# Contiguous attention scores, and turned probabilities in lots of four, three and two tiles

### What does this kernel compute?

```python
def one_block(qblk):                       # 128 queries; two maps (m) in each head
    s = jnp.einsum('bhmqd,bhmkd->bhmqk', qblk, k).astype(jnp.float32) * scale
    p = jax.nn.softmax(s, axis=-1)
    a = p[:, :, 0] - lam * p[:, :, 1]
    return jnp.einsum('bhqk,bhkd->bhqd', a.astype(v.dtype), v)
```

### Which lines change?

Three things change together. The scores of a map are laid out as 1040 contiguous columns that end at column 128 of the third bank: pieces of 400, 512 and 128 columns. No key stands twice, so the sums over doubled keys and their subtraction go. The probabilities' 9 tiles, and those of the values, are plain tiles of 128 keys (the last of 16), and they are turned in lots of 4, 3 and 2: lots 0 and 2 in bank 6, lot 1 in bank 2, columns 128 to 511, beside the last 128 columns of map 0's scores. Lot 1 waits for map 0's exponential of the turn, and the third piece of map 0's next scores waits for the low part of lot 1. In the order of work, ScalarE scales map 1 ahead of both exponentials, VectorE makes reciprocal and factor at the end of a turn, and TensorE makes lots 1 and 2 one after the other, with both later thirds of the product with the values ahead of lot 1. The pooled products and the two parts of a half product stay where they were.

```diff
+TILES = (range(0, 4), range(4, 7), range(7, NT))
+TURN_AT = ((6, 0), (2, P), (6, 0))
+SCORE0 = 2 * 512 + P - L
+PIECES = ((0, SCORE0, 512), (1, 0, 512), (2, 0, P))
...
+        def score_at(m, R):
+            return PS[0:R, 3 * m:3 * m + 3, :].rearrange("p b n -> p (b n)")[:, SCORE0:SCORE0 + L]
+
+        def turned_at(b, R):
+
+            n, (bank, at) = TILES[b], TURN_AT[b]
+            return slice(n[0], n[-1] + 1), PS[:, bank, at:at + len(n) * P].rearrange(
+                "p (n r) -> p n r", n=len(n))[:, :, 0:R]
...
                 if turn:
                     take_hi(s - 2, 0)
+                if 0 <= s - 1 < STEPS:
+                    scale_map1(s - 1)
                 if s < STEPS:
                     exps(s, 0)
                 if turn:
                     take_hi(s - 2, 1)
-                if 0 <= s - 1 < STEPS:
-                    scale_map1(s - 1)
                 if s < STEPS:
                     exps(s, 1)
...
-            def twice_counted(s):
+            def row_sums(s):
 
                 R, b = ROWS[s % NT], s % 2
                 dve.wait_ge(exp_done, 2 * s + 2)
-                for m, p in enumerate((probs_a[s % 3], probs_b[b])):
-                    twice = p[0:R, :].rearrange("p (c t) -> p c t", c=3)[:, 1:3, 0:2]
-                    done = count(dve.tensor_reduce(zs[0:R, b, 1, m:m + 1], twice, AX.XY, ALU.add))
-                return done
-
-            def row_sums(s, twice_done):
-
-                R, b = ROWS[s % NT], s % 2
-                dve.wait_ge(dve_chain, twice_done)
-                link(dve.tensor_tensor(zs[0:R, b, 2, :], zs[0:R, b, 0, :], zs[0:R, b, 1, :], ALU.subtract))
-                return count(dve.reciprocal(zs[0:R, b, 3, :], zs[0:R, b, 2, :]))
+                return count(dve.reciprocal(zs[0:R, b, 3, :], zs[0:R, b, 0, :]))
...
                 if turn:
                     take_lo(s - 2, 2)
+                if new:
+                    map1_factor(s, row_sums(s))
...
-                for c in range(3):
-                    for n in range(2):
-
-                        ins = pe.matmul(PS[0:R, 3 * m + c, 0:CHW], stk[b][:, m, n, P * q:P * q + R],
-                                        stk[b][:, m, 2, CHS * c:CHS * c + CHW], start=n == 0, stop=n == 1)
+                for n, (bank, lo, hi) in enumerate(PIECES):
+                    if m == 0 and n == 2 and s >= 3:
+                        pe.wait_ge(tr_lo, 3 * (s - 3) + 2)
+                    key = 512 * bank + lo - SCORE0
+                    for half in range(2):
+                        ins = pe.matmul(PS[0:R, 3 * m + bank, lo:hi], stk[b][:, m, half, P * q:P * q + R],
+                                        stk[b][:, m, 2, key:key + hi - lo], start=half == 0, stop=half == 1)
                 ins.then_inc(scores, 1)
...
                 if b == 0:
                     pe.wait_ge(diff_ready, s + 1)
-                if s or b:
-                    pe.wait_ge(tr_lo, 3 * s + b)
+                    if s:
+                        pe.wait_ge(tr_lo, 3 * s)
+                if b == 1:
+                    pe.wait_ge(exp_done, min(2 * (s + 2) + 1, 2 * STEPS))
+                if b == 2:
+                    pe.wait_ge(tr_lo, 3 * s + 1)
...
                 if s % 3 == 2 and s >= 5:
                     pv((s - 5) // 3, 1)
+                    pv((s - 5) // 3, 2)
                 if s in half_turns:
                     half_product(half_turns[s], (4, 5))
                 if turn:
                     transposes(s - 2, 1)
-                if s % 3 == 2 and s >= 5:
-                    pv((s - 5) // 3, 2)
+                    transposes(s - 2, 2)
                 if s in half_turns:
                     half_product(half_turns[s], (6, 7))
-                if turn:
-                    transposes(s - 2, 2)
```

More of the change, by code:

```diff
@@ L196, in block_kernel @@
         stk = [at(f"stk{i}", off, [2, 3, L], F32R) for i, off in ((0, 0), (1, 41344))]
-        probs_a = [at(f"probs_a{i}", 83200 + i * 4192, [LS]) for i in range(3)]
-        probs_b = [at(f"probs_b{i}", off, [LS]) for i, off in ((0, 83200 + 3 * 4192), (1, 197760))]
+        probs_a = [at(f"probs_a{i}", 83200 + i * 4192, [L]) for i in range(3)]
+        probs_b = [at(f"probs_b{i}", off, [L]) for i, off in ((0, 83200 + 3 * 4192), (1, 197760))]
         aT_hi = at("aT_hi", 170112, [NT, 3 * P], F32R)
@@ L755, in _ @@
                 act.wait_ge(proj_done, t + 1)
-                act.activation(v_hi[0:KEYS[t], t, :], PS[0:KEYS[t], 4 + t % 4, :], ACT.Copy).then_inc(proj_taken, 1)
+                act.activation(v_hi[0:ROWS[t], t, :], PS[0:ROWS[t], 4 + t % 4, :], ACT.Copy).then_inc(proj_taken, 1)
             cut_block_hi(0)
@@ L800, in exps @@
                 p = probs_a[s % 3] if m == 0 else probs_b[s % 2]
-                act.activation(p[0:R, :].rearrange("p (c t) -> p c t", c=3), PS[0:R, 3 * m:3 * m + 3, 0:CHW], ACT.Exp,
+                act.activation(p[0:R, :], score_at(m, R), ACT.Exp,
                                bias=nb[0:R, s % 2, m:m + 1], scale=SCALE, accum_out=zs[0:R, s % 2, 0, m:m + 1]
@@ L817, in take_hi @@
                     act.wait_ge(pv_third, s - 3 + b + 1)
-                act.activation(aT_hi[:, 3 * b:3 * b + 3, col:col + R],
-                               PS[:, 6, 0:3 * P].rearrange("p (n r) -> p n r", n=3)[:, :, 0:R], ACT.Copy).then_inc(tr_hi, 1)
+                ks, src = turned_at(b, R)
+                act.activation(aT_hi[:, ks, col:col + R], src, ACT.Copy).then_inc(tr_hi, 1)
             def take_pv(j):
@@ L1094, in _ @@
             for t in range(NT):
-                R = KEYS[t]
+                R = ROWS[t]
                 dve.wait_ge(proj_taken, t + 1)
@@ L1156, in row_max @@
                 dve.wait_ge(scores, 2 * s + m + 1)
-                return count(dve.tensor_reduce(mx[0:R, s % 2, m:m + 1], PS[0:R, 3 * m:3 * m + 3, 0:CHW], AX.XY, ALU.max))
+                return count(dve.tensor_reduce(mx[0:R, s % 2, m:m + 1], score_at(m, R), AX.X, ALU.max))
             def exp_bias(s, m, max_done):
@@ L1195, in take_lo @@
                 R, col = ROWS[s % NT], (s % 3) * P
+                ks, src = turned_at(b, R)
                 dve.wait_ge(tr_hi, 3 * s + b + 1)
-                dve.tensor_tensor(aT_lo[:, 3 * b:3 * b + 3, col:col + R],
-                                  PS[:, 6, 0:3 * P].rearrange("p (n r) -> p n r", n=3)[:, :, 0:R],
-                                  aT_hi[:, 3 * b:3 * b + 3, col:col + R].bitcast(F32), ALU.subtract).then_inc(tr_lo, 1)
+                dve.tensor_tensor(aT_lo[:, ks, col:col + R], src, aT_hi[:, ks, col:col + R].bitcast(F32),
+                                  ALU.subtract).then_inc(tr_lo, 1)
             def scale_o(j):
@@ L1211, in _ @@
                 if new:
[L1212 to L1218, removed]
+                    exp_bias(s, 0, row_max(s, 0))
                 if s == STEPS + 1:
@@ L1222, in _ @@
                     take_lo(s - 2, 0)
-                if last:
-                    map1_factor(s - 1, recip_done)
                 if new:
@@ L1413, in v_item @@
             def v_item(t):
-                R = KEYS[t]
-                toks = slice(KEY0[t], KEY0[t] + R)
-                pe.wait_ge(hT_ready, 2 * ((KEY0[t] + R - 1) // P + 1))
+                R = ROWS[t]
+                toks = slice(P * t, P * t + R)
+                pe.wait_ge(hT_ready, 2 * (t + 1))
                 if t >= 4:
@@ L1503, in transposes @@
                     pe.wait_ge(diff_ready, s + 1)
-                if s or b:
-                    pe.wait_ge(tr_lo, 3 * s + b)
[L1506 to L1511, removed]
+                    if s:
[4 more added lines that the diff above has]
+                    pe.wait_ge(tr_lo, 3 * s + 1)
+                bank, at = TURN_AT[b]
+                for n, kt in enumerate(TILES[b]):
+                    ins = pe.transpose(PS[0:ROWS[kt], bank, at + n * P:at + n * P + R],
+                                       probs_a[s % 3][0:R, P * kt:P * kt + ROWS[kt]], ident[0:R, 0:R])
                 ins.then_inc(tr_done, 1)
@@ L1523, in pv @@
                 pe.wait_ge(tr_lo, 3 * (3 * j + 2) + b + 1)
-                for kt in range(3 * b, 3 * b + 3):
-                    KR = KEYS[kt]
+                for kt in TILES[b]:
+                    KR = ROWS[kt]
                     for n, (v, a) in enumerate(((v_hi, aT_hi), (v_hi, aT_lo), (v_lo, aT_hi))):
@@ L1558, in mean_o @@
                     pe.wait_ge(ort, j)
+                if j == 2:
+                    pe.wait_ge(tr_lo, 3 * STEPS - 1)
                 pe.matmul(PS[:, o_bank(j), 0:W], dv_mean, o_sq[j % 2][:, 0:W], start=True, stop=True).then_inc(oms, 1)
```

### What did one profiled run look like?

The page is one execution under the profiler, slowest core; times in us unless marked ns, Lnnn a source line. Parts: engine busy times, 40 slices in busy tenths (PEclk is TensorE's granted clock), DMA queues, the critical chain, the costliest instruction groups (busy, mean ns, idle before and its releaser), DMA issues.

```text
span 1924.4 us, 38018 instructions
## 1 busy us (share of the span) xinstructions
PE 1771.9 (92%) x15796; PEld 1610.8 (84%) x15796; DVE 1513.2 (79%) x1583; ACT 1310.1 (68%) x1736; POOL 971.5 (50%) x579
## 2 busy tenths in 40 slices
PE   4999969999789349999999999999999999999996
PEld 4799847776545149999999999999999999999995
DVE  5128868888774678988988888888888889889883
ACT  5127767777622217777878878878878878778783
POOL 1045630000012019948659569568578587586581
PEclk8999989999889659999999999999999999999998
DMA  6012494141146339999999999999999999999993
GB/s 202 14 53 82 118 215 100 46 95 57 44 142 200 112 110 331 336 330 337 373 350 336 371 353 349 363 348 359 351 348 368 353 339 367 352 338 377 337 340 75
DMA packets 243226, 484.39 MB, mean 252 GB/s; under 512 B 9296, under 2 KB 28496, under 8 KB 242928
## 3 DMA queue, kind: packets, MB, share of 16 engines
q1 hardware_dynamic: 233968, 452.15, 66.3%
q0 software_dynamic: 9088, 29.83, 7.1%
HBM read 452.19 MB, written 29.75 MB: 250 GB/s over the span
## 4 chain that ended last, share of the span: by engine, by line
PE 64%; POOL 10%; DVE 9%; ACT 7%; issue 7%; DMA 1%; SPq 0%; ACTq 0%; DVEq 0%; POOLq 0%
PE PS L1716 14%; PE PS L1707 14%; PE PS L1710 7%; PE PS L1713 7%; POOL a_bf L682 4%; POOL act_f L681 3%; PE PS L1630 3%; PE PS L1495 3%; PE PS L1470 3%; PE PS L1549 3%; PE PS L1425 2%; POOL a_hl L689 2%; PE PS L1527 2%; ACT w_hi L937 2%; PE PS L1510 2%
## 5 line engine op out<-in xcount | busy, mean ns | idle before, releaser
L1329 DVE TENSOR_TENSOR w_lo<-raw,w_hi 128x2048 bf16<-128x2048 f32 x384 | 927.1, 2416 | 137.4 <-ACT w_hi L937 130.9
L937 ACT ACTIVATE w_hi<-raw 128x2048 fp32r<-128x2048 f32 x384 | 733.1, 1910 | 37.2 <-PE PS L1716 35.6
L681 POOL TENSOR_TENSOR act_f<-silu,up_s 128x260 f32<-128x260 f32 x128 | 204.1, 1594 | 298.4 <-issue 285.9
L1716 PE MATMUL PS<-x_hl,w_hi 128*128 128x260 f32 x2048 | 309.4, 293 | 0.0
L689 POOL TENSOR_TENSOR a_hl<-act_f,a_hl 128x260 fp32r<-128x260 f32 x128 | 287.0, 2257 | 26.4 <-ACT a_hl L960 26.4
L1707 PE MATMUL PS<-x_hl,w_hi 128*128 128x260 f32 x2048 | 291.0, 284 | 2.7 <-DVE x_hl L1365 1.2
L1707 PEld LDWEIGHTS PS<-x_hl,w_hi 128*128 128x128 f32 x2048 | 263.7, 189 | 3.9 <-DVE w_lo L1329 1.8
L1716 PEld LDWEIGHTS PS<-x_hl,w_hi 128*128 128x128 f32 x2048 | 260.6, 189 | 0.0
L682 POOL TENSOR_TENSOR a_bf<-silu,up_s 128x260 bf16<-128x260 f32 x128 | 230.8, 1803 | 0.0
L946 ACT ACTIVATE low_sum<-PS 128x260 f32<-128x260 f32 x320 | 123.3, 385 | 124.8 <-PE PS L1716 124.5
L1710 PE MATMUL PS<-x_bf,w_lo 128*128 128x130 bf16 x2048 | 164.4, 222 | 0.0
(11 more groups left out here) (198 smaller groups left out, 3034.3 us busy)
## 6 DMA issues: line engine op xcount, KB each, us to landing
raw<-in_w_gate SPq DMA_DIRECT2D x64, 2048.0 KB, 11.1
raw<-in_w_up SPq DMA_DIRECT2D x64, 2048.0 KB, 9.9
raw<-in_w_down SPq DMA_DIRECT2D x64, 2048.0 KB, 9.1
stk<-parts POOLq DMA_DIRECT2D x24, 520.0 KB, 9.5
w_raw<-in_w_in SPq DMA_DIRECT2D x12, 512.0 KB, 4.6
parts<-stage SPq DMA_DIRECT2D x16, 346.0 KB, 2.9
w_out_r<-in_w_out SPq DMA_DIRECT2D x2, 2048.0 KB, 19.2
sums<-out_half SPq DMA_DIRECT2D x16, 256.0 KB, 2.0
```

The lines of the kernel that those rows point to most:

```text
L681: pool.tensor_tensor(act_f[u][:], gate[:], up_s[u][:], ALU.mult).then_inc(a_mul, 1)
L937: act.activation(w_hi[n % CUT][:], raw[g % RAW][:, :, 256 * u:256 * u + 256], ACT.Copy).then_inc(hi_ready, 1)
L1329: dve.tensor_tensor(w_lo[n % CUT][:], raw[g % RAW][:, :, 256 * u:256 * u + 256], w_hi[n % CUT][:].bitcast(F32), ALU.subtract).then_inc(lo_ ...
L1716: ins = pe.matmul(PS[:, b + 1, 0:2 * CAP], hi[:, k, two], of_hl[:, k, :], start=False, stop=ends and k == KD - 1, skip_group_check=True)
```

### How fast was the old version?

| | |
|---|---|
| time, median of three runs | 1925.9 us (1924.78 to 1926.55) |
| the profiled execution: its time, its span | 1926.35 us, 1924.4 us |
| TensorE busy, share of the span | 1771.9 us, 92% |
| VectorE busy | 1513.2 us, 79% |
| ScalarE busy | 1310.1 us, 68% |
| scores (L1495), first and last start | 258.1 us, 513.0 us |
| row maximum of 128 rows (L1157), mean | 1237 ns |
| VectorE's wait before the difference (L1189) for the scaled map 1, 280 to 500 us | 13.0 us in 31 waits |
| ScalarE's wait for transposes (L818), 280 to 500 us | 57.0 us in 55 waits |

### What was predicted before the run?

The prediction took TensorE to bound most of the attention stage. Idle time of 23 us plus 11 for narrow pieces minus 4 gained made 30 us, moving all that follows: 1955 us, between 1932 and 1980.

### Faster or slower?

The kernel now needs 1.7% more time.

| | before | after |
|---|---|---|
| time, median of four runs each | 1925.3 us | 1957.8 us (1956.0 to 1958.2) |
| ratio, 95% interval | | 1.0172 (1.0154 to 1.0190) |
| span of the profiled execution | 1924.4 us | 1954.2 us |
| first start of the output projection after the attention | 548.98 us | 579.43 us |

The kernel became 32.5 us slower by the medians. In the two profiled executions the output projection starts 30.45 us later and the span is 29.8 us longer, so the time is lost in the attention stage and what follows moves with it.

The account below looks back on a forecast made before the run.

Parts of the forecast that it names:

- TensorE bounds the stage before, and VectorE's saving is off the path: Attention stage: TensorE is busy 20.46 of 21.00 us, so VectorE's saving of some 0.3 us a turn does not count.
- In a turn with a half product, transposes, their copy, scaling and exponential make a chain of 3.5 us, with 1.3 us of idle time on TensorE: Half-product turns: 3.5 us from first transposes to second lot, 2.2 us filled; TensorE idle some 1.3 us in each of 18.
- Nothing is lost in the turns that run two thirds of a value product instead: Turns with two thirds of a probability-value product: about 3.2 us of matmuls cover the gap, so no loss.
- Narrow score pieces cost 0.3 us a turn, 11 us in all: Scores' third piece of 128 columns: slower rate assumed, 0.3 us a turn on average, 11 us over 36 turns.
- The term of up to 0.6 us a turn: Four 128-column score pieces a turn, each 0.23 us instead of about 0.06 at the router's full float32 rate.
- The turns without half products gain 4 us: Attention turns without half products, which VectorE sets, should become 4 us faster in all.
- the main term: Half-product turns: TensorE idle some 1.3 us before the second lot of transposes in each of 18 turns, 23 us.

### Why was the prediction right about the time, and where it was not?

**The main cause.** TensorE's middle lot of transposes (lot 1 of the three in a turn) was made to wait for the turn's first exponential, and ScalarE was told to scale the other map ahead of that exponential. With these two things alone put into the kernel before (and VectorE's sums at the end of the turn, which belongs to that order), 21 turns at full clock lose 22.6 us, and the kernel takes 1970.5 us; with the whole change the 21 turns lose 22.8. The order alone costs 1.2 us there, the wait alone 10.2. The changed kernel with only the exponential put back ahead of the scaling takes 1935.5 us instead of 1957.8.

**TensorE bounds the stage before, and VectorE's saving is off the path: right.** TensorE was busy 20.46 of 21 us. The new layout and shorter VectorE work alone, with the lots of transposes and the orders of TensorE and ScalarE as before, took 1931.9 us, 6 us more than before and not less.

**In a turn with a half product, transposes, their copy, scaling and exponential make a chain of 3.5 us, with 1.3 us of idle time on TensorE: right, a little too large.** The trace has 3.47 us from the first transposes to the middle lot, and 1.13 us of idle matmul time. It is 1.13 us or little less in 15 of the 18 such turns and 0.56 to 0.65 in three, 18.5 us in all, where 23 were forecast. The Trainium skill, "PSUM — Partial Sum Buffer", section "PSUM bank collisions raise a hardware error", asks that an engine's writes and another's reads of one bank be kept apart by a semaphore even at different columns. That is why the lot must wait once it lies beside the scores; no run here tried it without the wait.

**Nothing is lost in the turns that run two thirds of a value product instead: wrong.** In most of them the middle lot's gap is covered, as forecast, but the step looked only at that gap. The scores' weight loads behind it wait 0.56 us until the lot's low part has left bank 2, and 0.20 us until the second map's exponential, which stands behind the lot's copy on ScalarE. From the first score matmul to the next turn's lot 0 it is 2.83 us (408.01 to 410.84) instead of 2.15 (392.12 to 394.27). Such a turn takes 6.80 us instead of 6.20, though 0.57 us of product work has moved out of it; with that counted it loses 1.2 us, some 9 us in the eight of them up to the 28th turn. In the three in which the product has 272 columns instead of 384, TensorE also waits 0.78 us for the exponential itself. With only the wait added to the kernel before, these turns grow by 0.4 us too, although they hold no half product.

**Narrow score pieces cost 0.3 us a turn, 11 us in all: wrong in size.** At full clock twelve score matmuls of a turn in which nothing waits take 2.05 us with pieces of 400, 512 and 128 columns, and 1.93 us with pieces of 348: 0.12 us more, and only where no other wait covers it. The term of up to 0.6 us a turn was also added up low: four pieces at 0.23 instead of 0.06 us make 0.7. The Trainium skill, "TensorE: Matmul & The Clock Gate", section "Back-to-back issue gap", has a matmul of 128 columns take about 81 ns in a stream with weight loads, where its columns over 2.4 GHz plus 2.5 ns would be 56. By that an estimate for four such pieces is 0.10 us a turn, and the trace agrees with 0.12. The layout costs something else besides: the ninth tile with 16 keys breaks the even spacing of the matmuls, 0.2 us in each value product.

**The turns without half products gain 4 us: wrong.** From the 29th to the 36th of VectorE's differences (one a turn) the kernel before takes 51.1 us and the changed one 53.2, 2.1 us more. They have the same chain and less to fill it with; TensorE waits 2.85 us for the exponential in one of them (at 542.5 us). The forecast named no row for its 4 us.

**The sum.** The forecast, 30 us, was 23 + 11 - 4. From the 2nd to the 29th difference, 27 turns that hold all half products, the changed kernel loses 29.0 us: 18.5 as idle time before the middle lot in the half-product turns, and of the remaining 10.5 some 9 in the value-product turns. The last turns lose 2.1 more. So the time was right through the main term, and partly by luck: a term that hardly shows (11) stood in for one that was missed (9), and a gain that didn't come (4) offset what the main term had too much (4.5).

**What stays open.** The exponential ahead of the scaling leaves the changed kernel 10 us above before. The layout's own 6 us and the wait are in that, but how much the lots of four and two give or take was not measured by itself.

### What carries over to other kernels?

Sharing a buffer between two stages turns a free order into a wait; before it is shared, follow the wait back on the engine that ends it, and put what the others wait for first in that engine's order. Work between two halves of a chain hides the chain only once: look at each kind of turn, and follow the loop from an instruction to itself one turn later, not only to the first idle gap. A wait and an order can cost twice together what they cost apart (10.2 and 1.2 us alone, 22.6 together, in 21 turns). Compare durations between stretches in which nothing waits: a set of scores of 2.05 us looks equal to one of 2.07, but 0.16 us of the 2.07 was a wait.

### What did the runs show of the hardware that was not expected?

- A matmul whose stationary operand has 16 rows, right behind ones with 128, starts 0.27 us after its predecessor, and the next one 0.28 us after it, instead of 0.175. The first weight load of the 16-row tile starts only after 0.25 us in which it waits for nothing that the profile shows.
- At full clock, score pieces of 128 columns cost little: 4160 columns of a turn in 2.05 us, 4176 in pieces of 348 in 1.93. At the 1.2 GHz level it depended on the queries: in the layout alone 12 score matmuls of 128 queries took 3.79 us (at 510.87 us) and 12 of the tile with 16 queries 3.46 (at 519.46 us); before, with 16 queries, they took 3.48 (at 510.29 us).
- The layout's cost is not even over the stage. The ten turns from the 26th to the 36th difference take 71.8 us before and 76.3 in the layout alone, with a lower mean granted clock there, 0.90 and 0.84. Before, after and in the layout alone:

```profile
454.83:526.64 71.81, 56.24 (x297) 42.89 (x296) 55.39 (x126) 48.05 (x86) 0.00 (x0) 0.90 0.18 60
```

```profile
481.56:558.61 77.05, 59.25 (x294) 44.41 (x294) 52.46 (x97) 47.43 (x88) 0.00 (x0) 0.89 0.17 56
```

```profile
458.32:534.57 76.25, 62.44 (x298) 46.78 (x298) 53.97 (x96) 47.48 (x86) 0.00 (x0) 0.84 0.16 57
```

  There the layout loses most of its 6 us: 4.3 us behind at the 31st difference, 9.3 at the 34th, 7.9 at the 36th. The slower scores of 128 queries are 0.3 us a turn of it, in two turns or so; why the clock was lower was not settled.
